# A fused two-layer encoder: the first layer's mixer pass in another order, its tap copies by sixteen 32x32 tiles, the pool weights folded into the output projection

**Trace summary.** How to read it: one execution, slowest core, us unless ns; L and a number is a source line. 1 busy time by engine, 2 the same in 40 slices (tenths; PEclk the granted TensorE clock), 3 DMA queues, 4 the chain that set the end, 5 groups by cost and what they waited for, 6 DMA issues and landing times.

```text
span 3249.3 us, 58762 instructions; the slowest of 8 cores (3240.1 to 3249.3 us)
## 1 busy us (share of the span) xinstructions
PE 3190.2 (98%) x19216; PEld 1462.2 (45%) x19216; DVE 2109.5 (65%) x3367; ACT 1408.3 (43%) x2164; POOL 687.7 (21%) x774
## 2 busy tenths in 40 slices
PE   7999999999999999999999999999999999999998
PEld 3444444444444444444444444444444444444443
DVE  4778784855747557574466767678566476485675
ACT  4556542433324334243777676763233242242331
POOL 5665602112022120220000000001121220211202
PEclk9999999999999999999999999999999999999999
DMA  8899988779899997695455554459556355573551
GB/s 154 164 181 189 171 222 250 224 174 236 208 240 219 190 260 220 189 229 180 150 182 178 174 169 156 160 163 297 180 174 207 133 183 181 163 220 132 171 207 64
DMA packets 210375, 612.86 MB, mean 189 GB/s; under 512 B 112144, under 2 KB 112400, under 8 KB 167824
## 3 DMA queue, kind: packets, MB, share of 16 engines
q1 hardware_dynamic: 202608, 541.81, 53.1%
q0 software_dynamic: 7472, 67.29, 15.7%
HBM read 558.88 MB, written 138.94 MB: 215 GB/s over the span
## 4 chain that ended last, share of the span: by engine, by line
PE 89%; DVE 4%; issue 2%; DMA 2%; SPq 1%; ACT 1%; POOL 1%; DVEq 0%; POOLq 0%; ACTq 0%
PE psb L326 36%; PE psb L492 18%; PE psb L511 13%; PE psb L334 10%; PE psb L648 2%; PE psb L425 2%; PE psb L470 1%; PE psb L606 1%; PE psb L611 1%; PE psb L634 1%; PE psb L480 1%; SPq L1402 1%; DMA R<-res 1%; PE psb L378 1%; PE psb L640 1%
## 5 line engine op out<-in xcount | busy, mean ns | idle before, releaser
L326 PE MATMUL psb<-xb,ring 128*128 128x512 bf16 x6368 | 1380.4, 379 | 4.3 <-DMA ring<-wsrc 2.8
L326 PEld LDWEIGHTS psb<-xb,ring 128*128 128x128 bf16 x6368 | 622.6, 98 | 757.0 <-issue 7.5
L794 ACT ACTIVATE cb<-psb,zero,vec 128x512 f32<-128x512 f32 x352 | 273.1, 776 | 842.9 <-PE psb L326 840.5
L492 PE MATMUL psb<-ring,gbuf 128*128 128x512 bf16 x2640 | 572.2, 379 | 2.9 <-DVE ple L1070 2.9
L492 PEld LDWEIGHTS psb<-ring,gbuf 128*128 128x128 bf16 x2640 | 258.1, 98 | 315.1 <-issue 4.3
L900 DVE TENSOR_TENSOR R<-R,psb 128x512 f32<-128x512 f32 x128 | 83.2, 679 | 462.8 <-PE psb L492 445.4
L855 ACT ACTIVATE Pt<-psb,zero 128x1024 bf16<-128x1024 f32 (+3 forms) x312 | 329.4, 1077 | 101.0 <-PE psb L611 98.5
L1253 POOL TENSOR_TENSOR rs<-mv,epst 128x1 f32<-128x1 f32 x128 | 37.3, 292 | 1499.7 <-DVE mv L908 1499.7
L786 ACT ACTIVATE ge<-cb,vec 128x512 f32<-128x512 f32 x352 | 253.2, 719 | 228.1 <-DVE cb L1008 227.9
L1284 POOL TENSOR_TENSOR R<-R,alpha_t 128x1024 f32<-128x1024 f32 x64 | 149.5, 2357 | 763.8 <-DMA R<-res 763.8
L1005 DVE SCALAR_TENSOR_TENSOR cb<-psb,vec,cb 128x511 f32<-128x511 f32 x352 | 263.6, 749 | 48.4 <-ACT gh L798 15.3
(11 more groups left out here) (123 smaller groups left out, 3070.3 us busy)
## 6 DMA issues: line engine op xcount, KB each, us to landing
ring<-wc SPq DMA_DIRECT2D x304, 1024.0 KB, 7.0
res<-R SPq DMA_DIRECT2D x96, 512.0 KB, 8.0
R<-res SPq DMA_DIRECT2D x96, 512.0 KB, 11.4
wc<-wsrc POOLq DMA_DIRECT2D x44, 1024.0 KB, 15.2
zrow<-zn SPq DMA_DIRECT2D x96, 256.0 KB, 10.3
ring<-wc SPq DMA_DIRECT2D x32, 768.0 KB, 16.3
X<-xN SPq DMA_DIRECT2D x32, 512.0 KB, 13.6
out<-R SPq DMA_DIRECT2D x31, 512.0 KB, 3.5
```

The lines of the kernel that those rows point to most:

```text
L326: i = pe.matmul(ps[b], lhsT=w[:, kc * 512 + col:kc * 512 + col + 128], rhs=src[:, kc, :], start=kc == 0, stop=kc == 7)
L492: i = pe.matmul(ps[bs[tb]], lhsT=gbuf[:, j, tb * 128:tb * 128 + 128], rhs=slot(L)[:, j8 * 512:j8 * 512 + 512], start=j == 0, stop=j == NFF ...
L794: act.activation(out=cb[j % 3][:, :], in_=ps[b], func=AF.Identity, bias=zero[:, :], scale=vcol(dw, 2 * NFF + j)).then_inc(*c_act.up((s, t, ...
```

**Old kernel.**

| what | value |
|---|---|
| time, median of 3 runs | 3250.65 us (3249.86 to 3251.95) |
| span of the profiled execution | 3249.3 us (the slowest core, core 2) |
| spans of the 8 cores | 3240.1 to 3249.3 us |
| busy over the span | TensorE 98%, VectorE 65%, ScalarE 43%, GpSimd 21% |
| chain that ended last | TensorE 89%, VectorE 4%, DMA 2% |

**Task.**

```python
def pool_conv_mixer(x, w_in, pool_w, pool_scale, dw_w, dw_b, cn_g, cn_b, w_out):
    u = x @ w_in                       # 1024 -> 512 (a) + 512 (b_val) + 512 (b_gate)
    ...
    for g, w in enumerate((2, 4, 8, 16)):      # 128 channels each
        mean = trailing mean of a over w frames
        groups.append(mean - a32[..., sl])
    d = jnp.stack(groups, axis=2).astype(x.dtype)
    y_a = jnp.einsum('bsgc,gcd->bsgd', d, pool_w).reshape(bsz, s, D_POOL) * pool_scale
    glu = b_val * jax.nn.sigmoid(b_gate)
    h = causal_dwconv(glu, dw_w, dw_b)         # width 31, depthwise
    y_b = jax.nn.silu(layer_norm(h, cn_g, cn_b))
    return jnp.concatenate([y_a, y_b], axis=-1) @ w_out
...
x = layer_norm(DEEPNORM_ALPHA * x + mixer(x), ln_mix_g[i], ln_mix_b[i])
```

**Patch.**

- The input projection computes the gate and value groups first and the pool channels last; each block of copies follows as soon as its channels are gated, no longer inside the output projection.
- A block of copies is sixteen matmuls of 32 rows and 32 columns each, at the sixteen places of a 4x4 grid of the array, instead of sixteen of 128 rows and 32 columns.
- `fold` multiplies the pool weights (times their scale) into the upper half of the output weights once, in the second tile. The four pool matmuls of each tile and their evictions go, and the output projection reads the pooled differences directly.
- The output projection of a tile comes after the convolution of the next; the column sums stand between its groups. ScalarE, not VectorE, writes the third copy of the convolution's result, and VectorE scales a tile's residual norm one tile later.

```diff
-W_A, W_GV, W_OUT, W_B, W_K, W_V, W_Q, W_O, W_D = 0, 1, 3, 5, 24, 26, 28, 30, 32
+W_GV, W_A, W_OUT, W_B, W_K, W_V, W_Q, W_O, W_D = 0, 2, 3, 5, 24, 26, 28, 30, 32
...
-    ycat = alloc("ycat", [8, T], BF16)
+    ycat = alloc("ycat", [4, T], BF16)
+    dbuf = [alloc("dbuf%d" % i, [4, T], BF16) for i in range(2)]
     hbuf = alloc("hbuf", [4, T], F32)
-    zb = [alloc("zb%d" % i, [T], BF16) for i in range(2)]
-    z2b = [alloc("z2b%d" % i, [T], BF16) for i in range(2)]
+    zb = [alloc("zb%d" % i, [T], BF16) for i in range(4)]
+    z2b = [alloc("z2b%d" % i, [T], BF16) for i in range(4)]
...
-            def win(t):
+            def gate_val(t, js):
...
-                for j in range(4):
+                for j in js:
...
                     feature_group(("gate", t, j), R6, slot(LA[blk]), j % 2 * 256, x)
                     feature_group(("val", t, j), R6, slot(LA[blk]), j % 2 * 256 + 128, x)
-                if t == NT - 1:
-                    release(LA[W_A], ("a", t, 3))
+                    if t == 1:
+                        cstats(0, j)
+                if t == NT - 1 and js[-1] == 3:
                     release(LA[W_GV], ("val", t, 1))
 
+            def a_groups(t, ms):
+                x = xb[nxb("A", t) % 2]
+                if t == 0 and ms[0] == 0:
+                    LA[W_A] = acquire(W_A)
+                for m in ms:
+                    feature_group(("a", t, m), R6, slot(LA[W_A]), m * 128, x)
+                if t == NT - 1 and ms[-1] == 3:
+                    release(LA[W_A], ("a", t, 3))
+
             def replicate(t, j):
 
-                for q in range(4):
-                    b = open_bank(("rp", t, j, q), R6)
-                    pe.wait_ge(*B.emptied(("val", t, j)))
-                    for s in range(4):
-                        i = pe.matmul(ps[b][32 * s:32 * s + 32, :], lhsT=ident[:, 32 * q:32 * q + 32],
-                                      rhs=glu_ext[:, j, 27 + s:539 + s], start=True, stop=True, skip_group_check=True,
-                                      tile_position=(0, 32 * s))
-                    i.then_inc(B.full[b], 1)
-
-            def wout(t, pool, also=None):
+                pe.wait_ge(*B.emptied(("val", t, j)))
+                bs = [open_bank(("rp", t, j, q), R6) for q in range(4)]
+                for s in range(4):
+                    for q in range(4):
+                        r = slice(32 * q, 32 * q + 32)
+                        i = pe.matmul(ps[bs[q]][32 * s:32 * s + 32, :], lhsT=ident4[r, :], rhs=glu_ext[r, j, 27 + s:539 + s],
+                                      start=True, stop=True, skip_group_check=True, tile_position=(32 * q, 32 * s))
+                        if s == 3:
+                            i.then_inc(B.full[bs[q]], 1)
+
+            def fold():
+
+                for h in range(2):
+                    LA[W_OUT + h] = acquire(W_OUT + h)
+                pe.wait_ge(*pw_dve.at("poolw"))
+                for h in range(2):
+                    for g in range(4):
+                        b = open_bank(("fold", h, g), R6)
+                        pe.matmul(ps[b], lhsT=poolw[:, g * 128:(g + 1) * 128],
+                                  rhs=slot(LA[W_OUT + h])[:, g * 512:g * 512 + 512], start=True,
+                                  stop=True).then_inc(B.full[b], 1)
+
+            def wout(t, pool, stats_of=None):
                 if t == 0:
...
-                    pe.wait_ge(*B.emptied(("pw", t, g)))
+                    pe.wait_ge(*mix_pool.at((t, g, "d")))
                 for j in range(4):
                     pe.wait_ge(*ycat_act.at((t, j)))
                 for tb in range(4):
+                    cols = slice(tb * 128, tb * 128 + 128)
                     for h in range(2):
-                        token_group(("A", t, "z", tb, h), pool, ycat, tb, slot(LA[W_OUT + h]))
-                    if also is not None:
-                        replicate(also, tb)
+                        b = open_bank(("A", t, "z", tb, h), pool)
+                        for kc in range(8):
+                            x = dbuf[t % 2][:, kc, cols] if kc < 4 else ycat[:, kc - 4, cols]
+                            i = pe.matmul(ps[b], lhsT=x, rhs=slot(LA[W_OUT + h])[:, kc * 512:kc * 512 + 512], start=kc == 0,
+                                          stop=kc == 7)
+                        i.then_inc(B.full[b], 1)
+                        if stats_of is not None and 2 * tb + h < 4:
+                            cstats(stats_of, 2 * tb + h)
...
-                m = pe.matmul(ps[6], lhsT=onesA[:, :], rhs=zb[j % 2][:, :], start=j == 0, stop=j == 3)
+                m = pe.matmul(ps[6], lhsT=onesA[:, :], rhs=zb[j][:, :], start=j == 0, stop=j == 3)
                 pe.wait_ge(*zb_act.at((t, j, 1)))
-                q = pe.matmul(ps[7], lhsT=onesA[:, :], rhs=z2b[j % 2][:, :], start=j == 0, stop=j == 3)
+                q = pe.matmul(ps[7], lhsT=onesA[:, :], rhs=z2b[j][:, :], start=j == 0, stop=j == 3)
...
-                    if j:
-                        cstats(t, j - 1)
-
-            def pool_proj(t):
-                for g in range(4):
-                    b = open_bank(("pw", t, g), R6)
-                    if t == 0 and g == 0:
-                        pe.wait_ge(*c_cast[0].at("poolw"))
-                    pe.wait_ge(*mix_pool.at((t, g, "d")))
-                    pe.matmul(ps[b], lhsT=poolw[:, g * 128:(g + 1) * 128], rhs=dbuf[:, g, :], start=True,
-                              stop=True).then_inc(B.full[b], 1)
...
             for t in range(NT):
-                win(t)
+                gate_val(t, (0, 1, 2))
+                replicate(t, 0)
+                gate_val(t, (3,))
+                replicate(t, 1)
+                a_groups(t, (0, 1))
+                replicate(t, 2)
+                a_groups(t, (2, 3))
+                replicate(t, 3)
+                if t == 1:
+                    fold()
+                conv(t)
                 if t:
                     wout(t - 1, R6, t)
-                else:
-                    for j in range(4):
-                        replicate(t, j)
-                if t:
-                    pool_proj(t)
-                conv(t)
-                if t == 0:
-                    pool_proj(t)
-            cstats(NT - 1, 3)
             for t in range(NT):
...
+                if t:
+                    act.wait_ge(*B.filled(("A", t - 1, "z", 3, 1)))
+                act.activation(out=ycat[:, j, :], in_=hbuf[:, j, :], func=AF.Silu, bias=vcol("conv_ln_b", j),
                                scale=vcol("conv_ln_g", j)).then_inc(*ycat_act.up((t, j)))
 
-            def take_pool(t):
-                for g in range(4):
-                    b, n = B.of(("pw", t, g))
-                    act.wait_ge(B.full[b], n + 1)
-                    act.activation(out=ycat[:, g, :], in_=ps[b], func=AF.Identity, bias=zero[:, :],
-                                   scale=vcol("pool_scale", g)).then_inc(B.free[b], 1)
-
-            def mixer0(t):
-                if t:
-                    conv_stats(t - 1)
-                for m in range(4):
+            def take_fold():
+                for h in range(2):
+                    for g in range(4):
+                        b, n = B.of(("fold", h, g))
+                        act.wait_ge(B.full[b], n + 1)
+                        act.activation(out=ring[3 + h][:, g * 512:g * 512 + 512], in_=ps[b], func=AF.Identity,
+                                       bias=zero[:, :]).then_inc(B.free[b], 1)
+
+            def take_a(t, ms):
+                for m in ms:
                     b, n = B.of(("a", t, m))
                     act.wait_ge(B.full[b], n + 1)
                     if t:
                         act.wait_ge(*mix_pool.at((t - 1, m, "halo")))
                     act.activation(out=a_ext[:, m, 15:527], in_=ps[b], func=AF.Identity, bias=zero[:, :]).then_inc(B.free[b], 1)
-                for j in range(4):
-                    if t and j:
-                        conv_silu(t - 1, j - 1)
-                    b, n = B.of(("gate", t, j))
+
+            def take_copies(t, j):
+                for q in range(4):
+                    b, n = B.of(("rp", t, j, q))
                     act.wait_ge(B.full[b], n + 1)
-                    if j >= 2:
-                        act.wait_ge(*B.emptied(("val", t, j - 2)))
-                    act.activation(out=th[j % 2][:, :], in_=ps[b], func=AF.Tanh, bias=zero[:, :],
-                                   scale=0.5).then_inc(B.free[b], 1)
+                    if t and j == 0 and q == 0:
+                        act.wait_ge(*glu4_dve.at(t - 1))
+                    act.activation(out=glu4[:, j, q, 28:540], in_=ps[b], func=AF.Identity, bias=zero[:, :]).then_inc(B.free[b], 1)
+
+            def gate_tanh(t, j):
+                b, n = B.of(("gate", t, j))
+                act.wait_ge(B.full[b], n + 1)
+                if j >= 2 or t:
+                    act.wait_ge(*B.emptied(("val", t, j - 2) if j >= 2 else ("val", t - 1, j + 2)))
```

(159 more changed lines are left out.)

50 lines of the change are left out of this document (11 added, 39 removed).

**Predicted.** TensorE was taken to bound the mixer pass. Savings of 34 us in seven tiles and 4 us in tile 0, against +5 us for the fold and +2 us for the norm, gave -31 us: 3220 us, range 3205 to 3242 us.

**Effect.** The kernel now needs 2.4% more time.

The changed kernel took 3331.5 us (median of 4 runs, 3315.8 to 3340.7) against 3250.65 us: a ratio of 1.0243 (of the means), 95% interval 1.0208 to 1.0278. It is slower by 2.4%, where 3220 us was forecast.

The account below looks back on a forecast made before the run.

Parts of the forecast that it names:

- The shorter tile: Mixer pass: copies and pool projection save TensorE 4 x 0.73 + 1.9 = 4.8 us in each of seven tiles, 34 us.
- The estimate of 0.25 us for a block: Tap copies in the mixer: sixteen matmuls at once take about 0.25 us a block, against 0.98 us before.
- the inference from the pairs of 64-row matmuls: Attention scores: 78 matmuls of 64 rows are busy 15.2 us, each pair taking one matmul's 386 ns, so row tiles overlap.
- the named way to slower: Tap copies: sixteen row-and-column tiles run one after another, 113 us against 31 us, ending near 3320 us; slower had 0.05.
- The fold: Done once in the mixer: eight matmuls, 1.7 us, and eight evictions of 0.6 us each, which the convolution awaits: +5 us.
- In tile 0: First mixer tile: copies hold TensorE from 41.35 to 49.01 us; spread between input projections they leave about half, -4 us.
- The step that failed is the term for the DMA: First FFN tile: DMA share already 1.00 in the seventh tile, so a shorter pass can leave it waiting for converted weights.
- A second term: Mixer: VectorE finishes the norm of two tiles back between the gates and needs GpSimd's roots: +2 us in all.
- the new copies by themselves: Tap copies in the mixer: four blocks a tile, each 0.73 us shorter, counted in each of seven tiles.

**Why the prediction was wrong.**

**The main cause.** The change made the first FFN tile's transposing load (256-byte packets, SyncE's queue) meet GpSimd's casting DMAs (32 KB packets) on the DMA engines. The load took 25 to 113 us to land instead of 20 to 25 us, and TensorE waited 7 to 76 us for it, each core a different time. With the casts held until the load has landed, and nothing else changed, the ratio to the kernel before fell from 1.0243 to 1.0029; with the casts of the kernel before issued about 5 us sooner and nothing of the change in it, the ratio was 1.025. The same hold in the kernel before gave 1.0001. The kernel before stood at the edge of this cliff: its first cast was issued 7.2 us behind the load, and the 4096 small packets had just passed when the first cast packets came; in the changed kernel it was 2.9 to 3.3 us. Why a gap that is nearly the same on all cores cost one of them 7 us and another 76 us is not shown.

The Trainium skill, "DMA: Bandwidth & Descriptors", section "Queues, rings and completion order", says that an engine takes turns between its queues a whole packet at a time. The traces agree with turns in so far as packets of both queues pass in the same stretches and one small packet held its engine 0.52 us on average next to casts; how turns come to 106 us for one load, with the casts slowed too (76 us for one against about 17 us), no run here shows.

**The shorter tile was forecast right.** It was to be 4.8 us shorter by copies and pool projection: 50.7 us became 45.4 to 45.9 us where no stop came in. The estimate of 0.25 us for a block of sixteen 32x32 matmuls was a little low (0.36 us), and the inference from the pairs of 64-row matmuls in the attention scores, that row tiles overlap, held; the named way to slower, one tile after another at 3.5 us a block, did not happen, and that its 3320 us lies near the measured 3331.5 us is chance. The fold, multiplying the pool weights into the output weights once, was put at +5 us and cost 5.1 us. In tile 0 the convolution began at 45.4 instead of 49.0 us, 3.6 us gained where 4 were said, but tile 1 then waited 3.4 us for its input.

**The step that failed is the term for the DMA.** The prediction named the right stretch and the wrong thing in it: a share of 1.00 in the seventh tile was read as "a shorter pass can leave the first FFN tile waiting for converted weights", and the range was closed at 3242 us, still below the old time. It asked how much the engines carry, not which transfers would now be in flight together. What would have told was there: in the trace of the kernel before, the load at 368.2 us and the first cast at 375.4 us; in the diff, the two things that set them. The casts follow the pool channels, now the last groups of the input projection instead of the first, and the load follows the last stores of the residual norm, which VectorE now finishes a tile later. Both move, and not by the same time.

**A second term was too small.** Finishing a tile's norm between the gates of the tile after next was put at +2 us, for GpSimd's roots. The roots were no wait: none of VectorE's waits is for them. The residual stores that follow it were: with the casts held, VectorE waited up to 19.4 us for such a store to land before it could write the buffer again, and TensorE stood 20.0 us behind VectorE in all on one core. With input loads (5.5 us), weight blocks (5.7 us), a gate (4.1 us) and a bank that ScalarE freed late in tile 1 (3.6 us) that is 39 us. In all, TensorE waited 37 us more in the first 620 us of that core than in the kernel before, and ran 24 us more at the lower of its clock levels, a term that the prediction did not have: 12 us by estimate. Together they are 49 us against the 36 us that the shorter tiles gave, which is why even without the collision the kernel stays 0.3% slower. With the casts spread evenly over the tiles the stop moved into the first FFN tile (13.0, 10.5 and 5.1 us), and with the last output projection placed later as well it became one of 45.8 us for a weight block, which arrived at the same time as before. So with the casts spread the early end of the mixer (392.8 to 396.6 us against 417.6 to 422.9 us) is a gain that the transfers behind it can't follow. That the held casts, which crowd just this place, are a part of it is likely and was not separated.

**What carried the gain was also not named.** The prediction priced the new copies by themselves. With the new copies alone, in the old order and with the casts held, the kernel took 3250.0 us, against 3248.8 us with the hold alone: TensorE stood for banks that VectorE empties. The Trainium skill, "TensorEngine Tiling (Array Packing)", section "PSUM Bottleneck", says that tiling speeds TensorE but not the emptying of PSUM; this trace agrees, with waits of 1.05 and 1.00 us in a tile that saves 2.4 us.

**What to carry to other kernels.**

Before pricing a change that moves a stage's end, list the transfers that the moved work releases, and where their packets will lie against each other: keep small-packet transposes and large-packet casts apart, as here their meeting cost 2.4%. If cores that did the same now differ by tens of microseconds, look for one DMA whose landing differs, before anything on the engines. And a stage shortened ahead of a burst of transfers keeps only what the burst allows; see which wait would come next before counting the gain.

**What the runs showed of the hardware.**

- A transposing load of 4096 packets passes within 9 us (1485, 2390 and 237 packets in three stretches of 3 us) and landed after 11 to 14 us with the casts held; beside casts it landed after 106.5 us, 147.1 us at worst. The casts suffered as much (medians of 76 and 130 us on two cores against 14 to 18 us). Both together moved 50 GB/s in 400 to 420 us with the engines busy throughout.
- Sixteen 32x32 matmuls of 512 columns, one for each place of the array and writing four PSUM banks, are through in 0.43 us, and the next group starts 0.37 us after the first of them.
- During a collision TensorE's own queue stopped for up to 85.4 us on a core, at a place where no semaphore explains it; it went on 1.5 us after a packet of the queue that the profile calls instruction.
- A stop costs more than its length: behind stops of 13.0 and 10.5 us the granted clock of a 6 us stretch was 0.69 and 0.60, and sixteen matmuls took 5.4 to 6.0 us instead of 3.6 us.
